# The first expert block gathered already turned, and filler products in the router's waits

## What was changed

The first full block is gathered with operands exchanged: the tokens' columns are the stationary operand and the one-hot matrix moves, so the product is the turned block itself, in banks 0 and 1, from where ScalarE copies it to `xgT[0]`. The columns are taken 128 in a row (q), not each eighth, so the first expert's `w1` and `w3` are loaded in the matching order, in pieces of 1 KB instead of 8 KB. The copies to `xg[0]` and the turns of this block are gone, and with them VectorE's wait for the gather in the middle of its plan. `h_full` starts on the first half of the turned block. At three places TensorE gets products that nobody reads (`keep_busy`, 2, 5 and 6 products of 128x512).

```diff
-            load_w13(bass.ds(layer * EXPERTS, 1), 0)
+            for w, name in enumerate(("w1", "w3")):
+                sp.dma_start(w13[0][:, w], d[name][bass.ds(layer * EXPERTS, 1)].rearrange("o (k p) f -> p (o k) f", p=P)).then_inc(w13_in[0], 16)
             load_w2(bass.ds(layer * EXPERTS, 1), 0)
...
-            act.wait_ge(r_pos_ps, upto(r_pos_ps, 3))
-            f(xg[0][:, SLAB:], ps[:, 5, :], ACT.Copy).then_inc(r_exp, 1)
             act.wait_ge(stored, own(stored, 0))
             turn_full(0)
...
             tt(chosen, rep(counting, NT), b3(r_first, BLOCK), ALU.is_equal).then_inc(r_picked, 1)
-            dve.wait_ge(r_pos_ps, upto(r_pos_ps, 2))
-            V.tensor_copy(xg[0][:, 0:SLAB], ps[:, 4, :]).then_inc(r_picked, 1)
...
             router(NP - 1)
+            pe.wait_ge(y_free, upto(y_free, NP))
+            keep_busy(0, 2)
             pe.wait_ge(ln_n, upto(ln_n, NT))
             turn_x(OUT_ORDER[NP], 2 * NT, NP)
             router(NP)
 
-
+            keep_busy(0, 5)
             pe.wait_ge(r_picked, upto(r_picked, 1))
...
             m.then_inc(r_pos_ps, 1)
+            keep_busy(0, 6)
             pe.wait_ge(y_free, upto(y_free, NT))
             pe.wait_ge(r_picked, upto(r_picked, 2))
-            for hf in range(2):
+            for q in range(KD):
                 for t in tiles:
-                    m = mm(ps[:, 4 + hf, :], chosen[0:rows[t], t, :], x[0:rows[t], t, hf * SLAB:(hf + 1) * SLAB], start=(t == 0), stop=(t == NP))
-                m.then_inc(r_pos_ps, 1)
+                    m = mm(ps[:, q // 4, q % 4 * P:(q % 4 + 1) * P], x[0:rows[t], t, q * P:(q + 1) * P], chosen[0:rows[t], t, :], start=(t == 0), stop=(t == NP))
+                if q % 4 == 3:
+                    m.then_inc(xgT_ps, 1)
...
-                pe.wait_ge(xgT_sb, i * 3 + 2)
+                if before is not None:
+                    pe.wait_ge(xgT_sb, i * 3 + 2)
                 for q in range(KD):
+                    if before is None and q % 4 == 0:
+                        pe.wait_ge(xgT_sb, q // 4 + 1)
...
-            pe.wait_ge(r_picked, upto(r_picked, 3))
-            pe.wait_ge(r_exp, upto(r_exp, 3))
-            turn_full(0)
             h_full(0, None)
```

More of the change, by code:

```diff
@@ L116 @@
     "sigm_done": 1, "e_rsb": 8, "e_p": 8, "c_vx": 5, "c_w": 20, "d_Tsb": 8,
-    "d_exp": 16, "d_pTsb": 16, "rms_r": 3, "o_low": 1, "o_rstd": 5, "r_exp": 3, "rows_moved": 2,
+    "d_exp": 16, "d_pTsb": 16, "rms_r": 3, "o_low": 1, "o_rstd": 5, "r_exp": 2, "rows_moved": 2,
     "n_std": 5, "idx_set": 2, "chain_v": 0, "z_sb": N_UNITS[0], "norm_sum": 1, "ws_s8": 1, "va_ready": 1, "w_sums": SUMS[0],
@@ L123 @@
     "e_pm": 8, "e_dg": 8, "e_xs": 8, "e_lf": 8, "e_ym": 8, "d_dg": 4, "d_ncr": 4, "d_lgx": 16, "d_y": 4,
-    "rms_s": 3, "merged": 3, "m_sb": 10, "y_free": 5, "o_var": 5, "ln_n": 5, "r_lg": 1, "r_e2": 1, "r_picked": 3,
+    "rms_s": 3, "merged": 3, "m_sb": 10, "y_free": 5, "o_var": 5, "ln_n": 5, "r_lg": 1, "r_e2": 1, "r_picked": 2,
     "planned": 2, "n_mean": 5, "n_done": 5, "xT_ps": 20, "z_ps": N_UNITS[0], "ws_ps": 2, "gate_ps": 1, "a_ps": 1,
@@ L128 @@
     "d_T": 4, "d_row": 4, "d_lg": 16, "d_pT": 16, "d_o": 16, "m_ps": 10, "e_fin": 1, "o_ps": 5,
-    "r_ps": 5, "r_pos_ps": 3,
+    "r_ps": 5, "r_pos_ps": 1,
 }
@@ L2540, in tensor_layer @@
             router(NP)
+            keep_busy(0, 5)
             pe.wait_ge(r_picked, upto(r_picked, 1))
-            picked = lambda t: r_pick[0:rows[t], t, :]
             G = NT * EXPERTS
```

## The computation

```python
def hier_moe(x, w_rg, b_rg, w_re, b_re, w1, w3, w2):
    g_logits = x @ w_rg + b_rg                       # best of 4 groups
    g_idx, g_w = argmax(g_logits), max(softmax(g_logits))
    e_logits = (x @ w_re[g] + b_re[g]) at g_idx      # 4 experts of that group
    top_v, top_i = top_k(e_logits, 2)
    w_pair = g_w * softmax(top_v)
    gates = sum(one_hot(g_idx * 4 + top_i) * w_pair) # over the two picks
    h = silu(x @ w1[e]) * (x @ w3[e])                # 1024 -> 256, each expert e
    return sum over e of (h * gates[e]) @ w2[e]      # 256 -> 1024
...
x = layer_norm(ALPHA * x + mixing_block(x, ...))
x = layer_norm(ALPHA * x + hier_moe(x, ...))
```

## Where the time went without the edit

| what | us |
|---|---|
| median of 3 runs | 1504.47 (1502.73 to 1505.22) |
| the profiled execution's own time | 1513.53 |
| its span | 1511.7 |
| TensorE busy in the span | 1363.7 (90%) |
| VectorE busy | 700.2 (46%) |
| ScalarE busy | 315.0 (21%) |
| GpSimd busy | 131.9 (9%) |
| expert stage of the first layer, first gather product to the last expert round | about 530 to 728 |
| the same of the second layer | about 1258 to 1475 |

### Its profile

The page is one execution under the profiler, slowest core; times in us unless marked ns, Lnnn a source line. Parts: engine busy times, 40 slices in busy tenths (PEclk is TensorE's granted clock), DMA queues, the critical chain, the costliest instruction groups (busy, mean ns, idle before and its releaser), DMA issues.

```text
span 1511.7 us, 19926 instructions
## 1 busy us (share of the span) xinstructions
PE 1363.7 (90%) x7656; PEld 766.2 (51%) x7656; DVE 700.2 (46%) x1397; ACT 315.0 (21%) x637; POOL 131.9 (9%) x118
## 2 busy tenths in 40 slices
PE   8999999989999689999599999998999987999980
PEld 6454446655654445554246554565655453555540
DVE  3686654556654521111435855455676443111117
ACT  2010024423311111111211010443332011111122
POOL 0000201100000060000200002011100005000002
PEclk9999989988689689999799999899897987999995
DMA  9308935677341469999803221567762234999975
GB/s 302 99 16 265 295 85 196 227 188 211 112 139 56 140 235 400 397 404 377 300 34 113 78 66 63 147 245 210 171 244 84 58 139 155 379 397 399 399 297 187
DMA packets 137678, 313.97 MB, mean 208 GB/s; under 512 B 51332, under 2 KB 83076, under 8 KB 116484
## 3 DMA queue, kind: packets, MB, share of 16 engines
q1 hardware_dynamic: 109616, 194.81, 37.4%
q0 software_dynamic: 12672, 86.51, 16.9%
q10 hardware_dynamic: 15316, 31.62, 5.9%
HBM read 265.56 MB, written 47.35 MB: 207 GB/s over the span
## 4 chain that ended last, share of the span: by engine, by line
PE 67%; issue 15%; DVE 8%; DMA 4%; ACT 3%; POOL 2%; ACTq 1%; SPq 0%; POOLq 0%; DVEq 0%
PE ps L2150 16%; PE ps L2521 7%; PE ps L2196 6%; PE ps L2589 4%; PE ps L2345 4%; PE ps L2133 2%; PE ps L2306 2%; DVE z L1228 2%; PE ps L2596 2%; PE ps L2327 2%; DMA ring<-in_w 2%; PE ps L2626 2%; ACT ring L913 1%; PE ps L2433 1%; PE ps L2032 1%
## 5 line engine op out<-in xcount | busy, mean ns | idle before, releaser
L1228 DVE TENSOR_TENSOR z<-z,ps 128x512 f32<-128x512 f32 (+1 forms) x118 | 68.3, 600 | 287.8 <-ACT z L913 212.4
L2150 PE MATMUL ps<-ring,x 128*128 128x512 f32 x400 | 178.6, 601 | 0.0
L913 ACT ACTIVATE ring<-ps 128x512 f32<-128x512 f32 (+2 forms) x186 | 95.8, 542 | 254.3 <-PE ps L2345 138.3
L913 ACT ACTIVATE z<-ps 128x512 f32<-128x512 f32 (+3 forms) x137 | 71.6, 535 | 346.7 <-PE ps L2589 130.2
L2589 PE MATMUL ps<-ring,z 128*128 128x512 f32 x304 | 140.1, 615 | 3.9 <-DMA ring<-in_w 2.3
L2150 PEld LDWEIGHTS ps<-ring,x 128*128 128x128 f32 x400 | 75.2, 192 | 90.4 <-issue 89.4
L2345 PE MATMUL ps<-tab,kbuf 128*128 128x128 f32 x512 | 87.9, 298 | 16.9 <-ACT ring L913 14.7
L2589 PEld LDWEIGHTS ps<-ring,z 128*128 128x128 f32 x304 | 58.0, 196 | 72.5 <-issue 71.6
L865 POOL DMA_INDIRECT kbuf<-in_cache_k,idx_k x32 | 33.8, 1055 | 541.5 <-DVE small L1470 331.1
L2345 PEld LDWEIGHTS ps<-tab,kbuf 128*128 128x128 f32 x512 | 60.1, 150 | 34.8 <-issue 18.1
L2196 PE MATMUL ps<-ring,xT 128*128 128x512 f32 (+1 forms) x192 | 72.7, 537 | 0.8 <-ACT xT L913 0.8
(11 more groups left out here) (287 smaller groups left out, 1896.8 us busy)
## 6 DMA issues: line engine op xcount, KB each, us to landing
ring<-in_w SPq DMA_DIRECT2D x114, 1024.0 KB, 10.9
ring<-in_w_in SPq DMA_DIRECT2D x16, 1024.0 KB, 6.2
expert_rows<-zero SPq DMA_DIRECT2D x1, 13056.0 KB, 54.3
expert_rows<-z ACTq DMA_DIRECT2D x19, 512.0 KB, 7.9
z<-expert_rows ACTq DMA_DIRECT2D x17, 512.0 KB, 11.0
ring<-in_w_in SPq DMA_DIRECT2D x4, 2048.0 KB, 14.3
z<-expert_rows ACTq DMA_DIRECT2D x19, 256.0 KB, 9.2
expert_rows<-z ACTq DMA_DIRECT2D x38, 128.0 KB, 6.2
```

The costliest lines, as they stand in the source:

```text
L913: return nc.scalar.activation(out, in_, fn, **kw)
L1228: return V.tensor_tensor(out, a, b, op)
L2150: m = mm(ps[:, bank, :], turned[:, k, :], part[:, k, :], start=(k == 0), stop=(k == QK - 1))
```

## Measured

The edit saved 0.71% of the run time.

The changed kernel takes 1491.95 us (median of 10 runs, 1486.54 to 1502.43), the kernel before in the same group 1505.13 us (10 runs). The ratio is 0.9929, with a 95% interval of 0.9901 to 0.9958: about 10.7 us are gained, between 6 and 15. Medians here are of all runs; ratios and intervals are of the fast runs alone, which leaves out executions more than 1.5% above the fastest of the same kernel, so a ratio need not be the quotient of two medians. The profiled execution has a span of 1496.6 us.

A forecast was written before the change was run, and what follows sets the result against it. Between attention and expert loop, TensorE waits for VectorE's routing chain at half clock; the half block's load then limits the start. Gains sum to 2 x 5.4 + 1.4 = 12 us: 1492.5 us, between 1484 and 1500.5.

The forecast's parts named there:

- A gather of 40 narrow products: Collecting the first full block: 40 products of 128 columns replace 10 of 512, about 9.5 us at full clock.
- The first expert product: After the gather: begins about 1.5 us behind it, runs 6.9 us instead of 9.37, ends some 7 us earlier.
- TensorE starts its rounds only 2 us earlier: Start of the expert loop: the half block's load, issued at 546.08 and taking some 6 us, limits the gain.
- before the fillers' part: Fillers' own terms: position products 1.4 us; last turns minus 1 us in the first layer, plus 2.4 in the second.
- The weights' head start: Expert loop: the next experts' weights start loading some 7 us earlier, while the DMA engines are full.
- the late stalls: TensorE's waits late in the expert loop, to be removed by the earlier weight loads: 2 us more gained.
- Two fillers in front of the last turns: Wait there 0.66 us, fillers 1.7 us warm, 3.4 cold: minus 1 us first layer, plus 2.4 second.
- The fear: Before the last turns: two fillers at the low clock take 3.4 us in a wait of only 0.66 us.
- The other side: Both layers: clock stays low, fillers overrun by 2.7 and 2.9 us, delaying the scatter; 1509 us; slower 0.06.

## Afterwards

### Why the prediction was right about the time and wrong in its steps

The forecast was 1492.5 us and faster; measured were 1491.95 us, at a ratio of 0.9929 (0.9901 to 0.9958). The main cause of the gain: in each round TensorE works on one full block and one half block of tokens, and it no longer holds up the first half block. In the traces this block is turned 8.1 us earlier in the first layer and 7.8 us earlier in the second, and the two expert stages end 14.5 us earlier in all. This has two shares. The gather, the product that collects the first full block, starts 3.2 us earlier, because with the fillers TensorE does the last turns, the router's last products and the position products (the running counts of each expert's tokens) at a granted clock of 0.86 and 0.99, where it was 0.50. Without the first two groups of fillers it started as late as before. And the stretch from the gather's start to the end of the first expert product falls from 25.6 and 24.8 us to 19.1 us in both layers. Each part of the change was run alone: with the fillers alone the stages gained 10.6 us, with the turned gather alone 6.3 to 6.9 us, together 14.5 us. They do not add up in full; with both of them TensorE waits for the half block's own load, 1.5 and 1.1 us, which is about what is missing. In whole times the fillers' part is shown (ratio 0.9954, 0.9922 to 0.9986), the turned gather's stays open: alone it measured 0.9991 (0.9954 to 1.0028) and 0.9913 (0.9867 to 0.9958).

Point by point:

- *A gather of 40 narrow products takes about 9.5 us at full clock, as many columns as before.* Wrong. It took 12.07 us, 151 ns for each of 80 instructions. The weight loads beside it were busy for 11.91 us without a gap, one every 149 ns; each is recorded at 182 to 192 ns, so they overlap. In the old gather of ten wide products, which with the fillers took 9.41 us, the loads were busy for only 3.43 us. So I read that with 128 moving columns the weight loads set the pace; no run changed them alone. The Trainium skill, page "TensorE: Matmul & The Clock Gate", section "LDWEIGHTS (loading the stationary operand)", says that a weight load's time goes by its columns, which it divides by 1.2 to get nanoseconds; for 128 columns that makes an estimate of 107 ns. In this trace float32 loads of 128 columns follow one another every 149 ns, and the measurement decides.
- *The first expert product begins 1.5 us behind the gather, runs in 6.9 us and ends 7 us earlier.* The mechanism was right, the sizes were off. It begins with no gap at all, since VectorE's plan and ScalarE's first copy are done under the gather, takes 7.13 us, and ends 9.7 and 8.9 us earlier. That makes good what the slower gather costs. The first expert's weights, loaded in 1 KB pieces, were no limit, as forecast: issued at 494.66 us in the first layer and landed at most 9.7 us later, they were needed at 530.39.
- *The half block's load takes some 6 us, so TensorE starts its rounds only 2 us earlier, before the fillers' part.* Too small. The forecast's own figures make 3.3 us, not 2: in the kernel before the first product ended at 555.55 us, and the load, issued at 546.08, would have landed at 552.28 by the 6.2 us taken for it. And these 6.2 us were the median of two loads of 3.7 and 8.7 us, the second of which ran beside the loop's weights. The one on the path took 3.7 us before and 3.8 us after. So the half block had landed 5.7 us before TensorE was ready for it; with GpSimd's scatter of the tokens to DRAM, and so the load's issue, 2.6 and 3.3 us earlier, the rounds start 8.1 and 7.8 us earlier. Taking a median of two unlike loads for the one on the path is the step that failed.
- *The weights' head start removes the late stalls, 2 us in each layer.* Wrong. The head start came: the loads were issued 9.7 and 8.9 us earlier. But in the loop of the kernel before, TensorE waited for weights for only 1.2 us in the first layer and 1.8 us in the second, less than the 4 us counted on, and after the change for 1.7 and 0.7 us. From the first half block's turn to the last one, the first layer took 152.7 us before and 154.9 us after, the second 172.2 and 170.7 us. The chain of waits in the first layer still runs through weight loads late in the loop. Before (start, length):

```profile
649.51 12.12 DMA ring<-in_w
...
688.77 12.19 DMA ring<-in_w
```

  And after:

```profile
615.83 11.26 DMA ring<-in_w
...
634.95 12.44 DMA ring<-in_w
...
647.51 7.13 PE ps L2592 x16
...
674.38 12.38 DMA ring<-in_w
```

  And when in the changed kernel the load that has the head start was issued 3 us later, the second layer ended only 0.9 us later. In the kernel's code each later load waits for TensorE to leave its buffer, so the lead of the first one need not carry through the loop. In the first layer TensorE also lost 1.7 us: behind its wait for the half block the clock fell, and the half block's first product took 5.36 us at a granted clock of 0.68 instead of 3.67 us.
- *Two fillers in front of the last turns cost 1 us in the first layer and gain 2.4 us in the second.* Not in the profiled execution: the clock was still full, the turns began 0.2 us later than before in either layer, and the gather came 3.2 us earlier in both. The fear was not idle, though: in the traced execution of the changed kernel with that load 3 us late the clock had fallen first, the fillers took 3.76 us for 1.96, and the first layer's gather started 22.42 us after the normalisation's last step, as late as without fillers. Of the six places where these fillers were traced, one went that way.
- *The other side, with fillers that overrun at the lower clock and a time of 1509 us:* it did not come. Even in that execution the first layer's stage ended 1.3 us earlier than before, at 229.2 us for 230.6 (mean of the two traces of the kernel before).

So the total was met by luck, because misses cancelled: the rounds' earlier start was put too low by 6 us in the first layer and 2 us in the second, the 4 us of removed stalls did not come, and the loop gave back some 1 us more. The stages then gained 14.5 us for a forecast of 12; the measured 10.7 us, between 6 and 15, do not tell the two apart.

### What to carry to other kernels

Work on the path between two stages is worth what it takes from the wait that ends last there, and that wait changes as soon as it is shortened: here it passed from TensorE's gather to the scatter and the load behind it. Filler products pay where they end before the wait does and where no gap follows before the real work; a gap of 3 us behind them gave back 1.5 to 3 us of the next product. For a load on the path take its own issue and use from the timeline, not a median over loads in different traffic.

### What was not expected of the hardware

A matrix instruction with 128 moving columns in float32 cost 151 ns beside a weight load every 149 ns, so exchanging the operands of the gather made it 2.7 us longer at full clock (12.07 against 9.41 us). In the stages it paid all the same, because eight turns and two of four copies went with it.

Where the clock falls is not fixed by the program: in the same place of the same instructions the router's 32 products took 3.65 us in one execution and 4.50 us in another, and the fillers behind them 1.96 or 3.76 us. The Trainium skill, page "TensorE: Matmul & The Clock Gate", section "What's actually happening", says that one kernel has a different number of slow matmuls at its start from run to run; here the like shows in the middle of a kernel.

What stays open: with the turned gather alone the half block's load was issued at 40.8 and 40.2 us in the first layer, against 38.6 before, with a gather that started at the same time. GpSimd issued the scatter's ten parts at the same times, the last at 33.7 to 33.8 us in both kernels; so the delay lies in their landing, 7.1 and 6.6 us after the last issue, against 4.8 and 4.9 before. No run here separates what held it back.
